# First two norms summed by matmuls over all row blocks, with the first loads, the first projections and the last norm and store reordered

**Trace summary.** One profiled execution on the slowest core, in us unless ns is written; L12 is line 12 of the kernel. 1 busy time (PEld: TensorE's weight loads), 2 busy tenths in 40 slices (PEclk: granted clock), 3 DMA queues, 4 the chain that ended last, 5 costly groups with the idle time before them and its releaser, 6 DMA issues.

```text
span 782.6 us, 14797 instructions; the slowest of 8 cores (778.5 to 782.8 us)
## 1 busy us (share of the span) xinstructions
PE 748.1 (96%) x4948; PEld 402.8 (51%) x4948; DVE 551.5 (70%) x717; ACT 379.3 (48%) x565; POOL 259.3 (33%) x315
## 2 busy tenths in 40 slices
PE   0999999999999999999999999999999999999996
PEld 0576665656556643544544544544544444444556
DVE  3847376777784778999899899899899505434345
ACT  2428777755854654555555555555555303111113
POOL 5015354342434442543443443443443300000000
PEclk9999999999999999999999999999999999999998
DMA  8999564644795950432242232232132580314023
GB/s 195 165 208 202 190 179 127 196 126 126 146 204 133 201 185 28 64 56 35 30 62 32 31 61 32 32 56 36 30 53 34 107 272 1 138 64 148 28 81 135
DMA packets 47880, 82.78 MB, mean 106 GB/s; under 512 B 9520, under 2 KB 32560, under 8 KB 47664
## 3 DMA queue, kind: packets, MB, share of 16 engines
q1 hardware_dynamic: 40368, 55.61, 24.9%
q0 software_dynamic: 6624, 25.69, 21.1%
q10 hardware_dynamic: 816, 0.56, 0.2%
HBM read 79.92 MB, written 19.71 MB: 127 GB/s over the span
## 4 chain that ended last, share of the span: by engine, by line
PE 84%; DMA 5%; DVE 3%; SPq 3%; issue 3%; ACT 1%; DVEq 0%; ACTq 0%
PE ps L550 38%; PE ps L588 20%; PE ps L444 12%; PE ps L526 8%; SPq L1356 3%; PE ps L565 3%; DMA arena<-xt 3%; DMA arena<-arena 3%; PE ps L487 2%; DVE arena L919 1%; DVE arena L930 1%; PE ps L509 0%; PE ps L502 0%; PE ps L492 0%; DVE arena L943 0%
## 5 line engine op out<-in xcount | busy, mean ns | idle before, releaser
L550 PE MATMUL ps<-arena 128*128 128x512 bf16 x1408 | 308.4, 378 | 2.9 <-DVE arena L930 1.2
L1042 DVE SCALAR_TENSOR_TENSOR arena<-ps,arena 128x1020 f32<-128x1020 f32 x176 | 222.4, 1277 | 31.1 <-ACT arena L755 21.9
L550 PEld LDWEIGHTS ps<-arena 128*128 128x128 bf16 x1408 | 135.0, 97 | 166.1 <-issue 4.4
L444 PE MATMUL ps<-arena 128*128 128x384 bf16 (+1 forms) x960 | 160.2, 322 | 7.8 <-DVE arena L919 5.8
L588 PE MATMUL ps<-arena 128*128 128x512 bf16 (+2 forms) x880 | 162.6, 347 | 0.0
L1275 POOL TENSOR_TENSOR arena<-arena 128x1020 bf16<-128x1020 f32 x44 | 103.7, 2357 | 123.1 <-DVE arena L1042 113.2
L755 ACT ACTIVATE arena<-ps,arena 128x1020 f32<-128x1020 f32 x88 | 97.7, 1110 | 92.6 <-PE ps L550 89.9
L444 PEld LDWEIGHTS ps<-arena 128*128 128x128 bf16 x960 | 91.5, 99 | 68.6 <-issue 16.9
L588 PEld LDWEIGHTS ps<-arena 128*128 128x128 bf16 x880 | 83.1, 98 | 78.5 <-issue 0.7
L1059 DVE TENSOR_TENSOR arena<-ps,arena 128x512 f32<-128x512 f32 (+2 forms) x40 | 24.4, 610 | 92.6 <-PE ps L588 92.6
L799 ACT ACTIVATE arena<-arena 128x512 f32<-128x512 f32 (+2 forms) x39 | 22.3, 572 | 127.3 <-DVE arena L1059 127.3
(11 more groups left out here) (97 smaller groups left out, 566.8 us busy)
## 6 DMA issues: line engine op xcount, KB each, us to landing
arena<-xt SPq DMA_DIRECT2D x20, 768.0 KB, 8.6
arena<-wup POOLq DMA_DIRECT2D x22, 512.0 KB, 6.2
x2d<-arena SPq DMA_DIRECT2D x10, 768.0 KB, 3.9
arena<-arena SPq DMA_DIRECT2D x64, 97.8 KB, 3.0
arena<-x2d SPq DMA_DIRECT2D x3, 2048.0 KB, 21.1
yt<-arena SPq DMA_DIRECT2D x6, 1024.0 KB, 4.2
arena<-wdn POOLq DMA_DIRECT2D x11, 512.0 KB, 6.4
arena<-winb POOLq DMA_DIRECT2D x4, 768.0 KB, 25.5
```

The costliest lines, as they stand in the source:

```text
L444: ins = e.matmul(ps[:, b, 0:n], lhsT=wt[:, k, off:off + 128], rhs=hT[i % 2][:, k, 0:n], start=(k == 0), stop=(k == 7))
L550: ins = e.matmul(ps[:, b, :], lhsT=wv[:, k, 128 * gv:128 * gv + 128], rhs=h2T[:, k, c0:c0 + 512], start=(k == 0), stop=(k == 7))
L1042: e.scalar_tensor_tensor(out=ac, in0=ps[:, b:b + 2, k:k + OW], scalar=wf(j, gv, k), in1=ac, op0=ALU.mult, op1=ALU.add).then_inc(s_ut, 1)
```

**Timings so far.**

| what | value |
| --- | --- |
| time before, median of 3 (lowest to highest) | 784.9 us (784.86 to 785.17) |
| the profiled execution, its time | 785.18 us |
| its span on the core shown (core 0; the eight cores: 778.5 to 782.8) | 782.8 us |
| TensorE busy, share of the span | 748.1 us, 96% |
| VectorE / ScalarE / GpSimd busy | 551.5 / 379.3 / 259.3 us |
| TensorE busy in 0 to 10, 10 to 20, 20 to 30, 30 to 40, 40 to 50 us | 0.56, 0.56, 9.59, 8.52, 10.00 us |
| DMA share in the same stretches | 0.74, 0.99, 1.04, 1.03, 1.09 |
| TensorE busy in the last 33 us | 24.96 us |
| TensorE's longest waits, each in all | 8.4 us (prm), 6.9 us (L908), 6.0 us (L919) |

**Reference program.**

```python
h = rmsnorm(x, norm_mix_g)                          # over D = 1024
a_val, a_gate, b_gate, c_gate, b_in = split(h @ w_in)          # 5 x 512 columns
ya = silu(head_layernorm(causal_dwconv31(a_val * sigmoid(a_gate)) + b)) * beta_a
yb = b_gate * causal_dwconv3(c_gate * b_in) * beta_b
x = x + concat(ya, yb) @ w_out
h = rmsnorm(x, norm_ffn_g)
up = causal_dwconv3(h @ w_up)                       # 2 x 2816 columns
x = x + (silu(up_gate) * up_val) @ w_down
y = rmsnorm(x, norm_final_g)                        # the convolution states are outputs too
```

**Patch.** The squares of chunks 0 and 1 are written as fp32r pairs of row blocks, and eight matmuls with ones per chunk (Np) sum them into one bank; the adds and fold on VectorE for these two go. Chunk 1's eight are placed around A(0,0). A(1,0) and A(1,1) come before A(0,3). Chunk 1's first half waits for chunk 0's first half, GpSimd's first weight load comes behind two memsets, and the other A weights wait for the first ones and no longer for the second x half. The loads of w_out and the second load of x for the residual wait for the second u4 copy. In the last block of the last stage N3 and its root come one tile later, and row block 7 is stored by SyncE apart. Further entries of the lists up to chunk 5 change places (not shown). Cut to its core:

```diff
+FIRST_A = [(0, 0), (0, 1), (0, 2), (1, 0), (1, 1), (0, 3), (1, 2), (1, 3)]
...
+    def nfirst(t):
+
+        return 1 if t == NB - 1 else 0
...
+    def summed(kind, i):
+
+        return i - 1 if kind == 1 else i + 1
+
+    def normed(kind, i):
+
+        if kind == 1 and i < 2:
+            return s_Np, 4 * i + 4
+        return s_N[kind], summed(kind, i)
...
+        def Np(i, q):
+
+            n = CHUNKS[i][0]
+            if q == 0:
+                b = tr_bank()
+                take(b, s_r[1], i + 1)
+                bank["N", 1, i] = b
+                if i == 0:
+                    e.wait_ge(s_dset, DSET["On_r"])
+            e.wait_ge(s_qp, 4 * i + q + 1)
+            b = bank["N", 1, i]
+            for k in range(2):
+                ins = e.matmul(ps[:, b, 0:n], lhsT=On_r, rhs=square_pair(i, q)[:, n * k:n * k + n],
+                               start=(q == 0 and k == 0), stop=(q == 3 and k == 1))
+            ins.then_inc(s_Np, 1)
...
-        cb(); N(1,0); A(0,0,'g'); A(0,0,'v'); A(0,1,'g'); A(0,1,'v'); N(1,1); A(0,2,'g'); A(0,2,'v'); A(0,3,'g'); A(0,3,'v'); A(1,0,'g'); A(1,0,'v')
-        A(1,1,'g'); A(1,1,'v'); A(1,2,'g'); A(1,2,'v'); A(1,3,'g'); A(1,3,'v'); B(0,0,'c'); B(0,0,'i'); B(0,0,'g'); B(0,1,'c'); B(0,1,'i')
...
+        cb(); Np(0,0); Np(0,1); Np(0,2); Np(0,3); A(0,0,'g'); Np(1,0); Np(1,1); A(0,0,'v'); Np(1,2); Np(1,3); A(0,1,'g'); A(0,1,'v'); A(0,2,'g')
+        A(0,2,'v'); A(1,0,'g'); A(1,0,'v'); A(1,1,'g'); A(1,1,'v'); A(0,3,'g'); A(0,3,'v'); A(1,2,'g'); A(1,2,'v'); A(1,3,'g'); A(1,3,'v')
+        B(0,0,'c'); B(0,0,'i'); B(0,0,'g'); B(0,1,'c'); B(0,1,'i'); B(0,1,'g'); B(0,2,'c'); B(0,2,'i'); B(0,2,'g'); B(0,3,'c'); B(0,3,'i')
+        B(0,3,'g'); B(1,0,'c'); B(1,0,'i'); B(1,0,'g'); B(1,1,'c'); cv(0,0); cv(0,1); ce(0,0); B(1,1,'i'); ce(0,1); B(1,1,'g'); va(0,0); B(1,2,'c')
...
-                if db == 0:
+                if db == nfirst(t):
...
+        def sqp(i, q):
+            n, w = CHUNKS[i][0], 2 * CHUNKS[i][0] * (q % 2)
+            e.wait_ge((d_xe if i else d_x)[q // 2], 16)
+            if 4 * i + q > 1:
+                e.wait_ge(s_Np, 4 * i + q - 1)
+            e.activation(out=square_pair(i, q), in_=x_rows(i, q // 2)[:, w:w + 2 * n], func=AF.Square).then_inc(s_qp, 1)
...
-        cbc(); sq(1,0,0); sq(1,0,1); sq(1,1,0); rt(1,0); sq(1,1,1); tab_silu(); th(0,0); th(0,1); tab_root(); rt(1,1); tab_silu(); th(0,2); th(0,3)
-        th(1,0); th(1,1); th(1,2); th(1,3); bc(0,0); bg(0,0); bc(0,1); bg(0,1); bc(0,2); bg(0,2); bc(0,3); bg(0,3); bc(1,0); yc(0,0); yc(0,1)
...
+        cbc(); sqp(0,0); sqp(0,1); sqp(0,2); sqp(0,3); rt(1,0); sqp(1,0); sqp(1,1); sqp(1,2); sqp(1,3); rt(1,1); tab_silu(); th(0,0); th(0,1)
+        th(0,2); th(1,0); th(1,1); th(0,3); th(1,2); th(1,3); bc(0,0); bg(0,0); bc(0,1); bg(0,1); bc(0,2); bg(0,2); bc(0,3); bg(0,3); bc(1,0)
...
-                if db == 0 and t > 0:
+                if t > 0 and db == nfirst(t):
...
-        st_last(4, 8, s_fn, 8 * (NB - 1) + 3)
+        st_last(4, 7, s_fn, 8 * (NB - 1) + 2)
...
-        def fold(kind, i, h):
-            n = CHUNKS[i][0] - (col0(i) if kind == 2 else 0)
-            q, a = squares(kind, i), sums(kind, i)[:, 0:n]
-            f = folded(kind, i, 0)
-            e.wait_ge(s_q[kind], nh(i, h))
-            e.tensor_tensor(out=q[:, 0:2 * n], in0=q[:, 0:2 * n], in1=q[:, 2 * n:4 * n], op=ALU.add).then_inc(f[0], 1)
...
-        setup(0); setup(1); wc_half(); fold(1,0,0); fold(1,0,1); ss(1,0); fold(1,1,0); m1(0,0); m1(0,1); m1(0,2); m1(0,3); m1(0,4); m1(0,5); m1(0,6)
-        m1(0,7); fold(1,1,1); mkL(0); ss(1,1); uu(0,0); mkL(1); uu(0,1); mkL(2); m1(1,0); m1(1,1); m1(1,2); m1(1,3); uu(0,2); m1(1,4); m1(1,5)
...
+        setup(0); setup(1); wc_half(); m1(0,0); m1(0,1); m1(0,2); m1(0,3); m1(0,4); m1(0,5); m1(0,6); m1(0,7); m1(1,0); m1(1,1); m1(1,2); uu(0,0)
+        uu(0,1); m1(1,3); m1(1,4); m1(1,5); m1(1,6); m1(1,7); uu(0,2); mkL(0); mkL(1); uu(1,0); mkL(2); uu(1,1); mkL(3); uu(0,3); uu(1,2); uu(1,3)
...
+                if (t, db) == (NB - 1, 7):
+                    a3(t, 6)
                 ad(t, db)
-                if db > 1:
+                if db > 1 and (t, db) != (NB - 1, 7):
                     a3(t, db - 1)
-                if t > 0 and db > 0 and db < 5:
-                    m3(t - 1, 2 * db - 2)
-                    m3(t - 1, 2 * db - 1)
+                m = db - 1 - nfirst(t)
+                if t > 0 and 0 <= m < 4:
+                    m3(t - 1, 2 * m)
+                    m3(t - 1, 2 * m + 1)
...
-                e.wait_ge(d_x[1], 16)
+                e.wait_ge(d_wa[0], 16)
...
         def ldwo(q):
             if q == 0:
-                e.wait_ge(d_u4[0], 256)
+                e.wait_ge(d_u4[1], 256)
             e.dma_start(out=w_out[:, 2 * q:2 * q + 2, :].rearrange("p k n -> p (k n)"), in_=wout[q]).then_inc(d_wo, 16)
...
-        set_ub(0); set_ident(); ldwa(0); set_ub(1); set_zb(); ldwa(1); ldwa(2); ldwa(3); set_i32(0); set_i32(1); set_i32(2); set_i32(3); ldwb(0)
...
+        set_ident(); set_ub(0); set_zb(); ldwa(0); set_ub(1); ldwa(1); ldwa(2); ldwa(3); set_i32(0); set_i32(1); set_i32(2); set_i32(3); ldwb(0)
...
+            if (i, h) == (1, 0):
+                e.wait_ge(d_x[0], 16)
...
         def ldxr(i, h):
             m = 2 * i + h
             if m == 0:
-                e.wait_ge(d_u4[0], 256)
+                e.wait_ge(d_u4[1], 256)
...
-        ldx(0,0); ldx(0,1); ldx(1,0); ldx(1,1); sp(0); ldx(2,0); ldx(2,1); sp(1); ldxr(0,0); ldxr(0,1); ldzs(); ldxr(1,0); ldx(3,0); ldx(3,1); sp(2)
+        ldx(0,0); ldx(0,1); ldx(1,0); ldx(1,1); sp(0); ldx(2,0); ldx(2,1); sp(1); ldzs(); ldxr(0,0); ldxr(0,1); ldxr(1,0); ldx(3,0); ldx(3,1); sp(2)
...
+        st_last(7, 8, s_fn, 8 * (NB - 1) + 3)
+        e.wait_ge(d_yl, 48)
...
```

More of the change, by code:

```diff
@@ L47, in n4, with nA @@
     return 4 * i + c + 1
+def nA(i, c):
+    return FIRST_A.index((i, c)) + 1 if i < 2 else 4 * i + c + 1
 def n8(i, k):
@@ L261, in by_k, with squares, square_pair @@
         return ap.rearrange("p (k n) -> p k n", k=4)
-    def squares(kind, i):
-        return SQe if (kind, i) == (1, 1) else SQ
+    def squares(kind, i, h):
+        return SQe if (kind, i, h) == (1, 2, 1) else SQ
+    def square_pair(i, q):
+        o = 384 + 2 * CW * (q % 2)
+        return ln_t[:, o:o + 2 * CHUNKS[i][0]]
     def seqs(ap):
         return ap.rearrange("p (s n) -> p s n", s=NSEQ)
+    def nfirst(t):
+        return 1 if t == NB - 1 else 0
     def wd_of(k, c0, w):
@@ L296, in build @@
     DSET = counts(["eps", "i32s", "ones", "Bd0", "Bd1", "Bd", "Bd_r", "nBd_r", "On_r", "Cf"])
-    PSET = counts(["ub0", "ident_f", "ub", "zb"])
+    PSET = counts(["ident_f", "ub0", "zb", "ub"])
     d_x = sems("x_in", 2)
@@ L321, in build @@
     s_N = {1: sem("norm1_mm"), 2: sem("norm2_mm")}
+    s_Np = sem("norm1_pair_mm")
     s_A = {w: sem(f"A{w}_mm") for w in "gv"}
@@ L333, in build @@
     s_q = {1: sem("square1"), 2: sem("square2")}
+    s_qp = sem("square_pair")
     s_r = {1: sem("root1"), 2: sem("root2")}
@@ L433, in N @@
             bank["N", kind, i] = b
-            e.wait_ge(s_ss[kind], i + 1)
-            if kind == 1 and i == 0:
-                e.wait_ge(s_dset, DSET["On_r"])
+            e.wait_ge(s_ss[kind], summed(kind, i))
             e.matmul(ps[:, b, 0:n], lhsT=On_r, rhs=sum_r[kind][:, 0:n], start=True, stop=True).then_inc(s_N[kind], 1)
+        def Np(i, q):
[12 more added lines that the diff above has]
+            ins.then_inc(s_Np, 1)
         def proj(b, wt, off, i):
@@ L450, in A @@
             if w == "g":
-                take(b, s_th, n4(i, c))
+                take(b, s_th, nA(i, c))
             else:
-                take(b, *((s_u32, c + 1) if i == LAST else (s_uu, n4(i, c))))
+                take(b, *((s_u32, c + 1) if i == LAST else (s_uu, nA(i, c))))
             bank["A", i, c, w] = b
@@ L608, in _ @@
[L608 to L611, removed]
@@ new lines, in _ @@
+        A(2,3,'v'); cv(1,2); cv(1,3); ce(1,2); B(2,0,'c'); ce(1,3); B(2,0,'i'); va(1,2); va(1,3); O(0,0); O(0,1); O(0,2); O(0,3); O(0,4); O(0,5)
+        O(0,6); O(0,7); B(2,0,'g'); N(1,3); B(2,1,'c'); B(2,1,'i'); B(2,1,'g'); cv(2,0); cv(2,1); A(3,0,'g'); A(3,0,'v'); ce(2,0); ce(2,1)
+        A(3,1,'g'); A(3,1,'v'); N(2,0); va(2,0); A(3,2,'g'); A(3,2,'v'); va(2,1); A(3,3,'g'); A(3,3,'v'); cv(2,2); B(2,2,'c'); B(2,2,'i'); cv(2,3)
+        B(2,2,'g'); ce(2,2); ce(2,3); B(2,3,'c'); B(2,3,'i'); B(2,3,'g'); va(2,2); va(2,3); O(1,0); O(1,1); N(1,4); O(1,2); O(1,3); O(1,4); O(1,5)
@@ new lines, in _ @@
+        O(1,6); O(1,7); cv(3,0); cv(3,1); B(3,0,'c'); A(4,0,'g'); A(4,0,'v'); ce(3,0); ce(3,1); A(4,1,'g'); A(4,1,'v'); N(2,1); va(3,0); A(4,2,'g')
+        A(4,2,'v'); va(3,1); A(4,3,'g'); A(4,3,'v'); cv(3,2); B(3,0,'i'); B(3,0,'g'); cv(3,3); B(3,1,'c'); B(3,1,'i'); B(3,1,'g'); B(3,2,'c')
+        B(3,2,'i'); B(3,2,'g'); ce(3,2); ce(3,3); B(3,3,'c'); B(3,3,'i'); B(3,3,'g'); va(3,2); va(3,3); O(2,0); O(2,1); N(1,5); O(2,2); O(2,3)
```

(88 more changed lines are left out.)

74 lines of the change are left out of this document (8 added, 66 removed).

**After the run.** The edit hardly moved the run time (+0.37%).

The changed kernel takes 787.8 us (median of 6 runs, 786.92 the fastest), the kernel before 784.9 us: 1.0037 times as long, 95% interval 1.0026 to 1.0048. The forecast was 779.3 us. (One of the six runs, at 810.3 us, was disturbed and is left out of the ratio.)

A forecast was written before the change was run, and what follows sets the result against it. TensorE, busy 96% of the span, was taken as the bound, so only idle time at start and end could be won: 784.9 - 4.5 (start) - 0.7 (norm) - 0.4 (store and add) = 779.3 us, range 775.5 to 783.

The forecast's parts named there:

- The B weights were long in flight and are wanted 4.5 us earlier; I expect most of them in time: Start of the kernel: most weights of the B projections land in time for TensorE's start 4.5 us earlier.
- The slower side: Transfers saturated from 10 to 80 us, TensorE waiting for B weights or chunk 2, plus stalls: 786.5 us, chance 0.07.
- TensorE's effective start comes 4.5 us sooner.: Start of the kernel: summing squares on TensorE moves its effective start from about 27.5 to 23, winning 4.5 us.
- The last x half of chunk 1 lands at about 21 us.: First loads: this x half, which landed at 22.50, has less ahead of it and lands at an estimated 21.
- The last norm and store bring 1.1 us.: End of the kernel: later norm of block 3 brings 0.7 us, smaller last store and earlier add about 0.4 us.
- The half with the norm: Last stage: moving the norm of block 3 one tile later removes TensorE's 0.66 us wait, counted as 0.7 us.
- The half with the store: Kernel's end: the smaller last store, issued by SyncE instead of ScalarE, and the earlier add bring about 0.4 us more.
- One sum for the kernel.: Whole kernel: gains at start and end taken off one time, 784.9 - 4.5 - 0.7 - 0.4 = 779.3 us.
- stalls of 1 to 2 us from the new order in the convolution stage: Convolution stage: the changed order makes new stalls adding 1 to 2 us, named only in the 786.5 us case.

**Why the prediction was wrong.**

**The main cause of the slower time (787.8 us, 779.3 forecast, 784.9 before) is the later bulk loads.** The change put the four loads of w_out (the output projection's weights) and the second load of x (for the residual) behind the same later event, the u4 copy of chunk 1, which ends near 70 us. The transfers then have a hole (share 0.40 at 70 to 75 us on the slowest core) and, at once, the second x, chunk 3's x and w_out to bring, and are still full at 90 to 95 us (1.03, against 0.32 before), just ahead of the output projection. TensorE waits for w_out by up to 4.0 us, or for ScalarE, whose squares of chunk 3 wait for x. On four cores it goes on at a granted clock of 0.50 for 3.4 us, and the first 64 matmuls of that projection take 8.8 us instead of 7.2, 1.6 us more. With w_out alone put back to its old place the kernel took 784.2 us (0.9993 of the kernel before), with the second x load alone put back 784.2 us (0.9985), with both 784.5 us, against 787.8 us (1.0037) with both late. Either one takes the loss away, so it is the pile-up and not w_out's own date: in the kernel before, w_out issued that late, with the second x out of the way, took at most 18 to 21 us to land on the eight cores instead of 24 to 27, and no core waited for it (786.1 us, ratio 1.0015 with an interval that includes 1).

Step by step:

- *"The B weights were long in flight and are wanted 4.5 us earlier; I expect most of them in time", and no word on w_out or the second x.* This is the step that failed. The diff moved two gates from the first u4 copy to the second, and the sum priced this move at nothing; with w_out put back the kernel is 3.5 us faster, so it cost more than the whole loss of 2.9 us. What was said of the B weights (the weights of the B projections) held: TensorE waited for them by 1.3 us on one core, 0.5 or less on the others. The slower side was named, 786.5 us by saturated transfers, but with the B weights or chunk 2 as its carrier and a chance of 0.07; its figure came near, its mechanism was another.
- *TensorE's effective start comes 4.5 us sooner.* Near right on the mean. On core 6 the first convolution matmul comes at 54.0 instead of 56.3 us, with 16 more projection matmuls ahead of it (8 in 1.33 us, 2.7 us in all): 5.0 us won. On core 1 it comes at 59.2 instead of 57.4 us, and the same count leaves 0.9 us won: this core waited for A tiles, 2.12 us at a stretch, and then had half the clock. Over the eight cores the means are 55.9 and 57.4 us, 4.2 us won. Some of that agreement is luck, since two errors behind it go against each other, as the next point says.
- *The last x half of chunk 1 lands at about 21 us.* It was squared at 19.07 us on the slowest core. The estimate was off on the good side, but the A tiles (the weights of the A projections) then came last, which the sum didn't see: three of the four now wait for the landing of the first and are issued at 14.88 instead of 9.91 us (core 1), and TensorE waits for A tiles by 1.1 to 2.8 us on seven cores. With the first loads in their old order the waits were no shorter, 4.1 to 5.2 us on four cores, now for the first tile. With two of the four tiles left out (and w_out early) the ratio fell to 0.9963, 2.4 us below the 0.9993 with all four.
- *The last norm and store bring 1.1 us.* On core 6 the last stage went from 171.5 to 171.1 us, 0.4. The half with the norm came out as forecast: up to the last add of the residual the stage is 0.6 us shorter (from 607.5 to 771.45 us before, 604.8 to 768.11 after). The half with the store missed: from that add to its issue the last store took 4.37 us instead of 4.07, and 0.2 us are lost by the end instead of 0.4 won.
- *One sum for the kernel.* The time is that of the slowest of eight cores. In the profiled run the mean over the cores didn't move (781.1 to 781.0 us), while the fastest won 2.6 us and the slowest lost 3.5; over five runs the mean is 782.3 us against 780.5 before, the fastest core 777.8 against 777.9.

What stays open: with w_out put back the kernel is still 5 us above the forecast of 779.3 us. The late A tiles are part of it (2.4 us went with two of the four left out), and so is the last stage, 0.7 us short of its 1.1. Another part is lost in the mixer. With w_out early the first convolution matmul is 3.7 us ahead of the kernel before on the mean of the cores, counted as above (56.4 us), and the first matmul of the last stage only 0.5 us (609.1 against 609.6). Between 40 and 260 us TensorE stands still for 4.4 us on the mean, against 2.6 before, though no core waits for w_out. The forecast had named stalls of 1 to 2 us from the new order in the convolution stage, on its slower side, and put none into the sum. Which entries of the reordered lists cause them was not tried.

**What to carry to other kernels.**

When a diff moves the gate of a large load, count what else sits behind the same gate and in the same list. The sign is a full stretch of transfers that reaches up to the consumer (a hole ahead of it costs nothing by itself), and putting back either of two piled loads may be enough. Read the waits core by core when the metric is the slowest core; a change that gives the best core 2.6 us in one run can still lose. Look at the cores of every run, too: the mean that stood still in the profiled run had risen by more than 1 us over five. A pause of 2 to 4 us in TensorE should be priced with the half clock that can follow it, here 1.6 us more on four of five cores.
